# An expert stream in twelve slots of 1 MB in place of six of 2 MB

## The chip, the cores and the metric

The kernel runs on one core of one Trainium2 chip. The metric is the device time of one execution, in microseconds (us). Engines: PE (TensorE, matrix multiplication), DVE (VectorE), ACT (ScalarE), POOL (GpSimd) and SP (SyncE, which here only issues transfers), and 16 DMA engines that move data between HBM and the core's on-chip memory. An engine works off its own list of instructions in order, and waits on semaphores that other engines or landed transfers raise.

## What is computed

One layer of an encoder, over 512 prompt rows and 32 sample rows of width 1024, all in 32-bit floats. After a token mixer (attention and a gated convolution) comes a mixture of experts, which is what matters here:

```
for each row: its best of 8 groups, then its 2 best of 8 experts in that group     # 544 rows x 2 assignments, 64 experts
y_e = (silu(x_e @ w_gate[e]) * (x_e @ w_up[e])) @ w_down[e]                        # 1024 -> 512 -> 1024
out = x + gate2 * (weighted sum of a row's two y)
```

Every expert has 1024x512 + 1024x512 + 512x1024 floats, 6.3 MB; all 64 have 402.7 MB, and each is read from HBM once.

## The kernel before, in words

The first part of the program (up to about 765 us) computes the adaLN vectors, the projection, attention and convolution, the mix with `w_out`, and the router. The second part is the expert loop, and a short end adds the results.

Experts go in pairs (32 pairs). A block is 64 row places for each of a pair's two experts, so that one block fills 128 partitions. A pair with an expert that has more than 64 rows takes a second block with the same weights. There are 32 blocks in a first loop and, if needed, up to 16 in a second one; a table `oinfo`, made on the chip by the router part, tells for each block which pair's weights it needs (`O_LD`), and for each pair after how many blocks in all its weights are done with (`O_END`).

The weights of a pair lie in `ws`, 96 KB on each partition, seen as six slots of 2 MB (`ws2`, L289). `pair_src` (L286) says what goes into each: slots 0 to 3 are `gate` first half, `up` first half, `gate` second half, `up` second half (halves of the 1024 inputs), slots 4 and 5 the halves of `down`. A slot holds, on each partition and for each of the two experts, 2048 neighbouring floats of the source. Each slot has a semaphore `slot_ld` (raised by 16 when its transfer has landed) and a semaphore `slot_used` (raised by one by PE after its last matmul with it in a block).

- SP (L422 to L438) loads the first pair in three lots, spread over the mixer's end where memory of `ws` comes free. Then it runs a loop over the other 31 pairs: for each slot in order it waits until the slot has been used `done` times (L437) and issues the next pair's transfer into it (L438). All weights go through SP's one queue, in this order.
- PE (`block_of_pair`, L857) waits for the block's gathered and transposed rows, then takes slots 0 to 3 in order, waits for each (L865), and adds up `gate` in bank 0 and `up` in bank 1 (L869). It then transposes the next block's rows (`rows_transposed`, L841), transposes the hidden rows (`hidden_transposed`, L849), and takes slots 4 and 5 (L875 to L883).
- ACT (`hidden`, L1075) does the silu when slot 2 is used up, copies the next block's rows after slot 3, and half of the output after slot 5. DVE (`hidden`, L1391) multiplies after slot 3, copies the transposed hidden rows, and the other half of the output after slot 5.
- POOL (`gather_and_scatter`, L570) gathers rows two blocks ahead and scatters the output rows, by indirect transfers on its own queue.
- After the last block SP waits for the scattered rows (L441), loads them back, and ACT and DVE add them up (L1097, L1419).

In the trace a 32-bit matmul is two records, so a slot is 16 records of PE in a block: L869 has 64 for a block, L880 has 32.

Of the kernel before, what the change touches and what calls it, by code (L numbers as in the profile page):

```python
# [48 lines left out]
CAP = 64  # L49
# [34 lines left out]
def encoder_step(nc, ins, outs):  # L84
    g = ins
    y_p, y_s, nk_p, nv_p, ncv_p, nk_s, nv_s, ncv_s = outs
    with ExitStack() as ctx:
# [15 lines left out]
        def sem(name):  # L103
            return ctx.enter_context(nc.semaphore(name))
# [15 lines left out]
        ws = sb("ws", [P, 6, 4096])  # L120
        wflat = ws[:, :, :].rearrange("p s n -> p (s n)")
# [87 lines left out]
        def route(n):  # L209
# [52 lines left out]
        xT = region(o + 2 * D, D).rearrange("p (k n) -> p k n", k=KT8)  # L262
# [3 lines left out]
        hTm = region(o + 8 * D, DE).rearrange("p (k n) -> p k n", k=4)  # L266
# [8 lines left out]
        ps = ctx.enter_context(nc.psum_tensor("ps", [P, 8, 512], F32))  # L275
# [5 lines left out]
        wg2 = g["w_gate"][0].rearrange("(q e) (p k) n -> q p e (k n)", e=2, p=P)  # L281
        wu2 = g["w_up"][0].rearrange("(q e) (p k) n -> q p e (k n)", e=2, p=P)
        wd2 = g["w_down"][0].rearrange("(q e) (p k) n -> q p e (k n)", e=2, p=P)
        x_rows = [g["x_prompt"][0, P * t:P * t + P, :] for t in range(4)] + [g["x_sample"][0]]
        y_rows = [y_p[0, P * t:P * t + P, :] for t in range(4)] + [y_s[0]]
        pair_src = [lambda q: wg2[q, :, :, 0:2048], lambda q: wu2[q, :, :, 0:2048],  # L286
                    lambda q: wg2[q, :, :, 2048:4096], lambda q: wu2[q, :, :, 2048:4096],
                    lambda q: wd2[q, :, :, 0:2048], lambda q: wd2[q, :, :, 2048:4096]]
        ws2 = [ws[:, i, :].rearrange("p (e n) -> p e n", e=2) for i in range(6)]  # L289
        wi = [ws[:, 4 + i // 4, (i % 4) * 1024:(i % 4) * 1024 + 1024].rearrange("p (k n) -> p k n", k=KT8)  # L290
              for i in range(6)]

# [27 lines left out]
        wi_ld = [sem(f"wi_ld{i}") for i in range(6)]  # L320
        wo_ld = sem("wo_ld")
        bias_ld, g1_ld, mods_ld = sem("bias_ld"), sem("g1_ld"), sem("mods_ld")
        slot_ld = [sem(f"slot_ld{i}") for i in range(6)]
        router_ld = sem("router_ld")
        yc_ld = [sem(f"yc_ld{i}") for i in range(NTT)]

# [28 lines left out]
        route_cst, M_rdy, cum_mm, dest_rdy = (sem(n) for n in ("route_cst", "M_rdy", "cum_mm", "dest_rdy"))  # L355
        slot_mm, table_rdy, oinfo_rdy = sem("slot_mm"), sem("table_rdy"), sem("oinfo_rdy")

        slot_used = [sem(f"slot_used{i}") for i in range(6)]
        xg_ld = [sem(f"xg_ld{i}") for i in range(2)]
        mxT_mm, mxT_act, mxT_dve = (sem(n) for n in ("mxT_mm", "mxT_act", "mxT_dve"))  # L360
        xg_zero = sem("xg_zero")
# [32 lines left out]
        def _(sp):  # L394
# [25 lines left out]
            sp.dma_start(wo_at[1].rearrange("p (k n) -> p k n", n=D), w_out[:, 3:7, :]).then_inc(wo_ld, 16)  # L420
            sp.dma_start(wo_at[2], w_out[:, 7, :]).then_inc(wo_ld, 16)
            sp.wait_ge(ada_mm, 12)  # L422
            sp.dma_start(ws2[0], pair_src[0](0)).then_inc(slot_ld[0], 16)
            sp.wait_ge(proj_mm, 2 + 6 * NJ)
            sp.wait_ge(g1_ld, 32)
            sp.wait_ge(mods_ld, 16 * 7)
            for s in (2, 5):
                sp.dma_start(ws2[s], pair_src[s](0)).then_inc(slot_ld[s], 16)
            sp.wait_ge(mix_mm, NTT)
            for s in (1, 3, 4):  # L430
                sp.dma_start(ws2[s], pair_src[s](0)).then_inc(slot_ld[s], 16)
            sp.wait_ge(oinfo_rdy, 1)
            with sp.Fori(0, NPAIR - 1) as i:
                done = sp.value_load(oinfo[0:1, bass.ds(O_END + i, 1)], min_val=1, max_val=NBLK)
                for s in range(6):

                    sp.wait_ge(slot_used[s], done)  # L437
                    sp.dma_start(ws2[s], pair_src[s](i + 1)).then_inc(slot_ld[s], 16)  # L438

            stored = sp.value_load(oinfo[0:1, O_ST:O_ST + 1], min_val=16, max_val=16 * NBLK)  # L440
            sp.wait_ge(y_st, stored)  # L441
# [167 lines left out]
        def _(pe):  # L609
# [8 lines left out]
            for a in range(2):  # L618
                last = nc.tensor.transpose(ps[:, 6, P + P * a:2 * P + P * a], pastk[:, P * a:P * a + P], ident[:, :])
# [34 lines left out]
            for c in range(4):  # L654
                last = nc.tensor.transpose(ps[:, 6, P * c:P * c + P], modrow[:, c, :], ident[:, :])
# [29 lines left out]
            for t, (c0, rows, _) in enumerate(TILES):  # L685
                if t >= 2:
                    pe.wait_ge(v_rdy, t - 1)
                for k in range(KT8):
                    for part, (x, w) in enumerate(((hT_hi, wv_hi), (hT_hi, wv_lo), (hT_lo, wv_hi))):
                        last = nc.tensor.matmul(ps[0:rows, 4 + t % 2, 0:256], x[:, k, c0:c0 + rows], w[:, k, :],  # L690
                                                start=(k == 0 and part == 0), stop=(k == KT8 - 1 and part == 2))
# [14 lines left out]
            with pe.Fori(0, NJ) as j:  # L706
# [14 lines left out]
                for i, (hh, t) in enumerate(ITEMS):  # L721
                    c0, rows, _ = TILES[t]
                    k0, w0, n = window(t)
                    if i >= 2:
# [4 lines left out]
                                     start=True, stop=True).then_inc(s_mm, 1)  # L729
# [127 lines left out]
            def block_of_pair(i, blk, u):  # L857

                loaded = pe.value_load(oinfo[0:1, bass.ds(blk + O_LD, 1)], min_val=16, max_val=16 * NPAIR)
                pe.wait_ge(mxT_act, blk + 1)  # L860
                pe.wait_ge(mxT_dve, blk + 1)
                for c in range(2):
                    for m in range(2):
                        s = 2 * c + m
                        pe.wait_ge(slot_ld[s], loaded)  # L865
                        w = ws2[s].rearrange("p e (k n) -> p e k n", k=4)
                        for k in range(4):
                            for e in range(2):
                                last = nc.tensor.matmul(ps[CAP * e:CAP * e + CAP, m, :], xT[:, 4 * c + k, CAP * e:CAP * e + CAP],  # L869
                                                        w[:, e, k, :], start=(c == 0 and k == 0), stop=(c == 1 and k == 3))  # L870
                        last.then_inc(slot_used[s], 1)
                rows_transposed(i + u, 1 - u)
                hidden_transposed(blk)
                for c in range(2):
                    pe.wait_ge(slot_ld[4 + c], loaded)  # L875
                    w = ws2[4 + c].rearrange("p e (k n) -> p e k n", k=2)
                    for k in range(2):
                        for h in range(2):
                            for e in range(2):
                                last = nc.tensor.matmul(ps[CAP * e:CAP * e + CAP, 4 + h, :], hTm[:, 2 * c + k, CAP * e:CAP * e + CAP],  # L880
                                                        w[:, e, k, 512 * h:512 * h + 512],
                                                        start=(c == 0 and k == 0), stop=(c == 1 and k == 1))
                    last.then_inc(slot_used[4 + c], 1)  # L883

            rows_transposed(0, 0)
            pe.wait_ge(oinfo_rdy, 1)
# [14 lines left out]
        def _(act):  # L901
# [171 lines left out]
                nc.scalar.activation(xT[:, 0:4, :], ps[:, 2, :].rearrange("p (k n) -> p k n", k=4), ACT.Copy).then_inc(mxT_act, 1)  # L1073

            def hidden(blk, u):  # L1075
                act.wait_ge(slot_used[2], blk + 1)
                nc.scalar.activation(sg, ps[:, 0, :], ACT.Silu).then_inc(silu_rdy, 1)  # L1077
                act.wait_ge(slot_used[3], blk + 1)
                rows_out(blk + 1)
                act.wait_ge(slot_used[5], blk + 1)  # L1080
                act.wait_ge(y_dve, blk + 1)
                nc.scalar.activation(yb[:, u, 0:512], ps[:, 4, :], ACT.Copy).then_inc(y_act, 1)  # L1082

# [20 lines left out]
        def _(dve):  # L1104
# [285 lines left out]

            def hidden(blk, u):  # L1391
                dve.wait_ge(silu_rdy, blk + 1)
                dve.wait_ge(slot_used[3], blk + 1)
                V.tensor_tensor(hh_, sg, ps[:, 1, :], ALU.mult).then_inc(hm_rdy, 1)  # L1394
                rows_out(blk + 1)
                dve.wait_ge(hTm_mm, blk + 1)
                V.tensor_copy(hTm, ps[:, 6, :].rearrange("p (k n) -> p k n", k=4)).then_inc(hTm_rdy, 1)  # L1397
                dve.wait_ge(y_free, blk + 1)
                dve.wait_ge(slot_used[5], blk + 1)
                V.tensor_copy(yb[:, u, 512:D], ps[:, 5, :]).then_inc(y_dve, 1)  # L1400


# [61 lines left out]
```

## Time and profile before

| | |
|---|---|
| median of 3 runs | 1814.07 us (1812.19 to 1815.24) |
| span of the profiled execution | 1811.6 us |
| PE busy | 1470.8 us (81%) |
| DVE, ACT, POOL busy | 398.0, 269.1, 333.5 us |
| SP's queue (q1) | 119648 packets, 468.21 MB, 64.6% of 16 engines' span |
| all transfers | 491.27 MB, mean 271 GB/s |

The span runs from the first to the last instruction of the one profiled execution; the runs' times have some 2.5 us around it. "Busy" is a sum over stages with different limits; which engine sets the pace in a stage is read from the chain of waits. The page divides the span in 40 slices of 45.3 us.

### The profile page before, as it was taken

What the parts mean: (1) busy time and instruction counts of PE and PEld (TensorE: products, weight loads), DVE (VectorE), ACT (ScalarE), POOL (GpSimd) and SP (SyncE); (2) the same over time, 40 slices, a digit from 0 to 9 for tenths busy, and PEclk for the clock granted to TensorE, in tenths of its full rate; (3) what the DMA queues carried; (4) which work ended last, traced back from release to release, by engine and by line L of the source; (5) the groups of instructions that cost most, each with busy time, mean ns of one, the idle gap of its engine ahead of it and who ended that gap; (6) DMA issues with size and microseconds to landing.
All of it is one profiled execution on the core that took longest, in us unless ns stands there. A gap on an engine that the chain in (4) does not pass through costs nothing.

```text
span 1811.6 us, 21590 instructions
## 1 busy us (share of the span) xinstructions
PE 1470.8 (81%) x8206; PEld 836.3 (46%) x8207; DVE 398.0 (22%) x884; ACT 269.1 (15%) x544; POOL 333.5 (18%) x522
## 2 busy tenths in 40 slices
PE   3679999999999999299977878787777777799972
PEld 2678888788889745233322222222222222233320
DVE  1633433442442232611010101010101010011104
ACT  2312312323231212001000000000000000001001
POOL 2453434344241000101101010101010010101110
PEclk8787898799789998599999999999999999999996
DMA  9451331232130544097999999999999999866995
GB/s 324 129 150 49 99 104 52 87 110 92 54 109 24 194 145 165 8 379 324 420 420 420 421 421 420 421 421 420 420 420 420 420 417 411 355 270 281 420 421 210
DMA packets 135826, 491.27 MB, mean 271 GB/s; under 512 B 14188, under 2 KB 66188, under 8 KB 86108
## 3 DMA queue, kind: packets, MB, share of 16 engines
q1 hardware_dynamic: 119648, 468.21, 64.6%
q0 software_dynamic: 12624, 13.57, 2.4%
q10 hardware_dynamic: 3532, 9.21, 1.6%
q8 instruction: 14, 0.23, 0.1%
q14 instruction: 8, 0.07, 0.0%
HBM read 495.86 MB, written 25.50 MB: 288 GB/s over the span
## 4 chain that ended last, share of the span: by engine, by line
PE 43%; DMA 43%; DVE 7%; ACT 3%; issue 3%; SPq 1%; ACTq 0%; POOL 0%; DVEq 0%; POOLq 0%
DMA ws<-in_w_down 39%; PE ps L664 13%; PE ps L880 8%; PE ps L869 6%; PE ps L789 4%; PE ps L726 3%; PE ps L757 3%; ACT arena L1000 2%; DVE arena L1183 2%; DMA ws<-in_w_in 1%; PE ps L744 1%; DMA ws<-in_w_up 1%; PE ps L809 1%; PE ps L627 1%; DVE small L1206 1%
## 5 line engine op out<-in xcount | busy, mean ns | idle before, releaser
L869 PE MATMUL ps<-ws,arena 128*64 128x512 f32 x2240 | 519.4, 612 | 139.1 <-DMA ws<-in_w_gate 79.5
L869 PEld LDWEIGHTS ps<-ws,arena 128*64 128x64 f32 x2240 | 160.9, 140 | 495.5 <-issue 322.6
L664 PE MATMUL ps<-ws_r 128*128 128x274 f32 x1600 | 300.4, 308 | 9.7 <-issue 9.7
L880 PE MATMUL ps<-ws,arena 128*64 128x512 f32 x1120 | 253.8, 598 | 45.4 <-DVE arena L1397 30.3
L664 PEld LDWEIGHTS ps<-ws_r 128*128 128x128 f32 x1600 | 250.7, 205 | 16.4 <-issue 15.1
L376 POOL TENSOR_TENSOR held<-small 128x1 f32<-128x1 f32 x195 | 38.6, 201 | 1086.6 <-ACT arena L1082 631.4
L664 PE MATMUL ps<-arena_r,ws_r 128*128 128x274 f32 x800 | 176.9, 305 | 0.0
L880 PEld LDWEIGHTS ps<-ws,arena 128*64 128x64 f32 x1120 | 75.2, 136 | 199.8 <-issue 124.6
L1394 DVE TENSOR_TENSOR arena<-arena,ps 128x512 f32<-128x512 f32 x35 | 24.1, 688 | 632.8 <-PE ps L869 632.8
L664 PEld LDWEIGHTS ps<-arena_r,ws_r 128*128 128x128 f32 x800 | 137.0, 204 | 0.0
L507 POOL TENSOR_TENSOR ws_r<-ws,ws_r 128x1024 fp32r<-128x1024 f32 x48 | 117.5, 2449 | 3.8
L1077 ACT ACTIVATE arena<-ps 128x512 f32<-128x512 f32 x35 | 20.9, 597 | 430.3 <-PE ps L869 430.3
L1400 DVE COPY arena<-ps 128x512 f32<-128x512 f32 x35 | 24.2, 692 | 274.9 <-PE ps L880 274.9
L789 PE MATMUL ps<-ws,merged 128*128 128x512 f32 (+1 forms) x160 | 73.3, 621 | 0.0
L1082 ACT ACTIVATE arena<-ps 128x512 f32<-128x512 f32 x35 | 20.9, 598 | 326.6 <-DVE arena L1400 326.6
L757 PE MATMUL ps<-vcur,arena 128*128 128x64 f32 (+2 forms) x288 | 60.1, 344 | 11.2 <-ACT arena L1016 11.0
L757 PEld LDWEIGHTS ps<-vcur,arena 128*128 128x128 f32 (+2 forms) x288 | 52.1, 250 | 20.5 <-ACT arena L1016 13.6
L726 PE MATMUL ps<-kcur,arena 64*128 64x256 f32 (+2 forms) x160 | 51.4, 456 | 9.8 <-DVE arena L1185 9.2
L1000 ACT ACTIVATE arena<-arena,small 128x256 f32<-128x256 f32 (+2 forms) x80 | 36.5, 458 | 116.1 <-DVE small L1207 116.1
L846 PEld LDWEIGHTS ps<-ident,arena 128*128 128x128 f32 x288 | 35.5, 195 | 35.2 <-issue 28.4
L1073 ACT ACTIVATE arena<-ps 128x512 f32<-128x512 f32 x36 | 21.5, 598 | 202.3 <-PE ps L846 202.3
L505 POOL CAST ws_r<-ws 128x1024 fp32r<-128x1024 f32 x48 | 51.1, 1065 | 0.0
(254 smaller groups left out, 1123.8 us busy)
## 6 DMA issues: line engine op xcount, KB each, us to landing
ws<-in_w_gate SPq DMA_DIRECT2D x64, 2048.0 KB, 26.7
ws<-in_w_down SPq DMA_DIRECT2D x64, 2048.0 KB, 26.5
ws<-in_w_up SPq DMA_DIRECT2D x64, 2048.0 KB, 26.9
ws<-in_w_ada SPq DMA_DIRECT2D x12, 2048.0 KB, 8.8
ws<-in_w_in SPq DMA_DIRECT2D x48, 512.0 KB, 3.8
ws<-yc_dram SPq DMA_DIRECT2D x4, 1024.0 KB, 8.1
merged<-in_x_prompt SPq DMA_DIRECT2D x4, 512.0 KB, 5.7
biasq_dram<-bias_dram POOLq DMA_DIRECT2D x1, 2048.0 KB, 16.3
```

The source lines that it names most:

```text
L376: return eng.tensor_tensor(cell, epsc, epsc, ALU.add)
L505: pool.tensor_copy(wi_hi[i], wi[i]).then_inc(w_high, 1)
L507: pool.tensor_tensor(wi_lo[i], wi[i], wi_hi[i].bitcast(F32), ALU.subtract).then_inc(w_low, 1)
L664: last = nc.tensor.matmul(ps[:, 2 * buf + h, 0:HALF], w[:, k, :], x[:, k, HALF * h:HALF * h + HALF], start=(k == 0 and part == 0), stop=(k ...
L726: nc.tensor.matmul(ps[:, S_BANK[i % 2], 0:n], qT[HD * hh:HD * hh + HD, c0:c0 + P], kcur[HD * hh:HD * hh + HD, k0:k0 + n], start=True, stop ...
L757: last = nc.tensor.matmul(ps[0:rows, 6 + hh, HD * t:HD * t + HD], pT[0:m, i % 2, P * kk:P * kk + rows], vcur[0:m, tile, :], start=(kk == f ...
L789: last = nc.tensor.matmul(ps[0:rows, 2 * (t % 2) + h, 0:512], merged[:, k, c0:c0 + rows], wo[k][:, 512 * h:512 * h + 512], start=(k == 0), ...
L846: last = nc.tensor.transpose(ps[:, 2 + k // 4, P * (k % 4):P * (k % 4) + P], src[:, k, :], ident[:, :])
L869: last = nc.tensor.matmul(ps[CAP * e:CAP * e + CAP, m, :], xT[:, 4 * c + k, CAP * e:CAP * e + CAP], w[:, e, k, :], start=(c == 0 and k == ...
L880: last = nc.tensor.matmul(ps[CAP * e:CAP * e + CAP, 4 + h, :], hTm[:, 2 * c + k, CAP * e:CAP * e + CAP], w[:, e, k, 512 * h:512 * h + 512] ...
L1000: nc.scalar.activation(s_all[0:rows, i, w0:w0 + n], s_all[0:rows, i, w0:w0 + n], ACT.Exp, bias=negm[0:rows, i:i + 1], accum_out=den[0:rows ...
L1183: ch(V.reciprocal(rq, rq))
```

## The change

`ws` is seen as twelve slots of 1 MB in place of six of 2 MB. The slots take the same memory in the same order: new slots 2i and 2i + 1 are the halves of the old slot i. What lies in them is ordered anew: for each quarter of the 1024 inputs `gate`, then `up` (slots 0 to 7), then the four quarters of `down` (slots 8 to 11). Each slot has a transfer, a `slot_ld` and a `slot_used` of its own. SP issues twelve transfers for a pair, each behind its own wait; PE waits twelve times in a block and raises twelve semaphores. The matmuls are the same; those of `gate` and `up` now take turns after every 4 instructions in place of 8. ACT and DVE wait for slots 6, 7 and 11, which end at the same matmuls as 2, 3 and 5 did.

```diff
-        pair_src = [lambda q: wg2[q, :, :, 0:2048], lambda q: wu2[q, :, :, 0:2048],
-                    lambda q: wg2[q, :, :, 2048:4096], lambda q: wu2[q, :, :, 2048:4096],
-                    lambda q: wd2[q, :, :, 0:2048], lambda q: wd2[q, :, :, 2048:4096]]
-        ws2 = [ws[:, i, :].rearrange("p (e n) -> p e n", e=2) for i in range(6)]
+        pieces = [(w, c) for c in range(4) for w in (wg2, wu2)] + [(wd2, c) for c in range(4)]
+
+        def piece(s, q):
+            w, c = pieces[s]
+            return w[q, :, :, 1024 * c:1024 * c + 1024]
+
+        ws2 = [wflat[:, 2048 * i:2048 * i + 2048].rearrange("p (e n) -> p e n", e=2) for i in range(12)]
...
-            sp.dma_start(ws2[0], pair_src[0](0)).then_inc(slot_ld[0], 16)
+            for s in (0, 1):
+                sp.dma_start(ws2[s], piece(s, 0)).then_inc(slot_ld[s], 16)
...
-            for s in (2, 5):
-                sp.dma_start(ws2[s], pair_src[s](0)).then_inc(slot_ld[s], 16)
+            for s in (4, 5, 10, 11):
+                sp.dma_start(ws2[s], piece(s, 0)).then_inc(slot_ld[s], 16)
...
-            for s in (1, 3, 4):
-                sp.dma_start(ws2[s], pair_src[s](0)).then_inc(slot_ld[s], 16)
+            for s in (2, 3, 6, 7, 8, 9):
+                sp.dma_start(ws2[s], piece(s, 0)).then_inc(slot_ld[s], 16)
...
-                for s in range(6):
+                for s in range(12):
 
                     sp.wait_ge(slot_used[s], done)
-                    sp.dma_start(ws2[s], pair_src[s](i + 1)).then_inc(slot_ld[s], 16)
+                    sp.dma_start(ws2[s], piece(s, i + 1)).then_inc(slot_ld[s], 16)
...
-                for c in range(2):
+                for c in range(4):
                     for m in range(2):
                         s = 2 * c + m
                         pe.wait_ge(slot_ld[s], loaded)
-                        w = ws2[s].rearrange("p e (k n) -> p e k n", k=4)
-                        for k in range(4):
+                        w = ws2[s].rearrange("p e (k n) -> p e k n", k=2)
+                        for k in range(2):
                             for e in range(2):
...
-                for c in range(2):
-                    pe.wait_ge(slot_ld[4 + c], loaded)
-                    w = ws2[4 + c].rearrange("p e (k n) -> p e k n", k=2)
-                    for k in range(2):
-                        for h in range(2):
-                            for e in range(2):
...
+                for c in range(4):
+                    pe.wait_ge(slot_ld[8 + c], loaded)
+                    w = ws2[8 + c]
+                    for h in range(2):
+                        for e in range(2):
...
-                act.wait_ge(slot_used[2], blk + 1)
+                act.wait_ge(slot_used[6], blk + 1)
...
-                act.wait_ge(slot_used[3], blk + 1)
+                act.wait_ge(slot_used[7], blk + 1)
...
-                act.wait_ge(slot_used[5], blk + 1)
+                act.wait_ge(slot_used[11], blk + 1)
...
-                dve.wait_ge(slot_used[3], blk + 1)
+                dve.wait_ge(slot_used[7], blk + 1)
...
-                dve.wait_ge(slot_used[5], blk + 1)
+                dve.wait_ge(slot_used[11], blk + 1)
```

## Rows read from the trace of the kernel before

**Rows 1.** The page, 40 slices: what the DMA engines moved, GB/s.

```profile
GB/s 324 129 150 49 99 104 52 87 110 92 54 109 24 194 145 165 8 379 324 420 420 420 421 421 420 421 421 420 420 420 420 420 417 411 355 270 281 420 421 210
```

**Rows 2.** The page, the chain that ended last, shares by line.

```profile
DMA ws<-in_w_down 39%; PE ps L664 13%; PE ps L880 8%; PE ps L869 6%; PE ps L789 4%; PE ps L726 3%; PE ps L757 3%; ACT arena L1000 2%; DVE arena L1183 2%; DMA ws<-in_w_in 1%; PE ps L744 1%; DMA ws<-in_w_up 1%; PE ps L809 1%; PE ps L627 1%; DVE small L1206 1%
```

**Rows 3.** The chain in order of time: start us, us, what.

```profile
767.78 16.19 PE ps L869 x64
...
816.86 21.27 DMA ws<-in_w_down
...
838.17 3.65 PE ps L880 x16
841.83 13.73 PE ps L869 x64
...
888.45 23.35 DMA ws<-in_w_down
...
1565.91 27.98 DMA ws<-in_w_down
...
1597.58 13.73 PE ps L869 x64
...
1644.17 13.73 PE ps L869 x64
...
1681.23 21.90 DMA ws<-in_w_up
...
1775.60 3.68 PE ps L880 x16
```

**Rows 4.** SP's timeline: start us, us, engine, line, operation, tiles, count.

```profile
773.87 0.39 SPq L438 DMA_DIRECT2D ws<-in_w_gate  x1
777.13 0.39 SPq L438 DMA_DIRECT2D ws<-in_w_up  x1
...
845.46 0.38 SPq L438 DMA_DIRECT2D ws<-in_w_gate  x1
...
1601.21 0.38 SPq L438 DMA_DIRECT2D ws<-in_w_gate  x1
...
1647.80 0.38 SPq L438 DMA_DIRECT2D ws<-in_w_gate  x1
```

**Rows 5.** Stretches: us, busy time (records) per engine, PEclk, DMA share, GB/s.

```profile
765.00:773.90 8.90, 8.07 (x26) 3.69 (x28) 0.69 (x1) 1.88 (x2) 1.76 (x5) 0.59 0.23 63
836.00:845.50 9.50, 8.76 (x42) 2.76 (x40) 0.69 (x1) 0.60 (x1) 1.22 (x2) 1.00 0.06 22
...
1576.00:1594.00 18.00, 12.69 (x64) 4.74 (x64) 1.98 (x3) 1.20 (x2) 1.89 (x6) 1.00 0.26 103
...
1634.00:1648.00 14.00, 13.13 (x68) 5.26 (x66) 2.67 (x4) 2.48 (x3) 1.20 (x2) 1.00 0.04 11
```

**Rows 6.** The page, part 5 (silu) and part 6 (issues, us to landing).

```profile
L1077 ACT ACTIVATE arena<-ps 128x512 f32<-128x512 f32 x35 | 20.9, 597 | 430.3 <-PE ps L869 430.3
...
ws<-in_w_down SPq DMA_DIRECT2D x64, 2048.0 KB, 26.5
ws<-in_w_up SPq DMA_DIRECT2D x64, 2048.0 KB, 26.9
```

**Rows 7.** Queues in 602:606, 645:650 and 900:1400: packets, MB, share of 16 engines.

```profile
DMA packets 430, 1.70 MB, mean 424 GB/s; under 512 B 18, under 2 KB 18, under 8 KB 428
q1 hardware_dynamic: 430, 1.70, 103.2%
...
q1 hardware_dynamic: 276, 2.13, 100.6%
...
q1 hardware_dynamic: 27016, 208.31, 100.1%
q0 software_dynamic: 4752, 1.85, 1.4%
```

**Rows 8.** Issues of `w_ada`, 2 KB pieces: duration ns, min/median/max.

```profile
L402 SPq DMA_DIRECT2D ws<-in_w_ada x4: 392/2062/5293, 12.5 to 17.1; - x4
```

## Prediction of the time after the change

> **What bounds the kernel now.** I read the page's 40 slices first. The GB/s row splits the run at about slice 17 [rows 1]. Before it the engines mostly move under 200 GB/s. From there to the end it is about 420, with two soft places: slice 18 (324) and slices 34 to 36 (355, 270, 281). That second part is the expert loop. The chain by line [rows 2] puts 39% of the span on one kind of piece, the landing of `w_down`. The reader should see that this name is only the last slot of a pair: PE waits for the whole stream, and the stream's last piece has this name.
>
> The chain in order of time then says which engine sets the pace where [rows 3]. From 888.45 to 1593.9 every pair is the same, 23 times: PE multiplies some 3.7 us with the last slot, then 23 to 28 us pass until the next pair's last slot lands (the first and the last of the 23 stand there). Where a pair of experts has a second block (the same weights used twice), the chain runs over PE alone: 841.83 to 888.45, and 1597.58 to 1681.23. A block on PE alone is 23.3 us (two from 1597.58 to 1644.17), a pair of the stream 31 to 32 us (1565.91 to 1597.58 with its multiplication). So the stream bounds, and PE only where it has two blocks for one load.
>
> The third view is SP's timeline, which shows when slots are given back and reloaded [rows 4], beside the engines' share in four stretches [rows 5]. The stream stands still in four places: before 773.87 (63 GB/s), 836 to 845.5 (22 GB/s), 1576 to 1601 (103 GB/s up to 1594, no reload before 1601.21) and 1634 to 1648 (11 GB/s). Each of them ends when SP reloads slot 0, that is when PE has finished the first slot of a pair's last block. Outside these places the stream has no gap: SP has five transfers queued, since a transfer lands 26.5 to 26.9 us after its issue [rows 6] and moves in about 5 (2.1 MB at 420 GB/s).
>
> **Part 1: slots given back earlier.** Bytes, matmuls, copies and the order of all of them stay; a slot is 8 matmul records in place of 16, so PE needs half as long between a landing and giving the slot back. Where the stream is queued five deep, an earlier return is worth nothing: the queue hides it. It counts where the stream has run dry, and at the end.
> - Start. Block 0 begins at 767.78, slot 0 is reloaded at 773.87: 6.09 us for 16 records, against 3.43 warm (13.73 us for 64 records). The clock was 0.59 of full over this stretch [rows 5], and the block is 2.46 us longer than a warm one (16.19 against 13.73), all of it in the first slot. With half the cold records in the first eight, these take 2 x 1.72 = 3.4 us, and 2.5 us are saved (ends 1.7 and 3.0, all warm or evenly cold). From the reload on the stream is continuous to 836, so this shifts the landing at 838.13.
> - First dry place. Last landing 838.13, then 3.65 us of PE, then block 3's first slot, reload at 845.46. Both halve: (3.65 + 3.43) / 2 = 3.5 us.
> - Second and third. Last landing 1593.89, 3.65 us with the last slot (1.8 saved); then two blocks of 23.3 us on PE, unchanged, and the first slot of the second block of that pair, 1644.17 to the reload at 1647.80 (1.7 saved). The reload of 1601.21 also comes 3.5 us earlier, but is worth nothing: its stream is done by 1634 and waits. Together 3.5 us. What is late next is the stream from 1647.80 on, which is on the chain from 1681.23 to the end.
> - End. Last landing 1775.55, 3.68 us of PE before `yb` can be copied: 1.8 us saved.
> Sum 2.5 + 3.5 + 3.5 + 1.8 = 11.3 us less. For the halving to hold, the slot before the last must be worked off when the last lands: landings lie 31/12 = 2.6 us apart, a slot's work is 1.83. SP's next pointer load and waits are as before.
>
> **Part 2: shorter pieces.** This is the part of the change with a cost. Each row of a slot is one contiguous run of the source. It was 2048 floats, 8 KB, and becomes 1024 floats, 4 KB, so each engine gets 192 packets for a pair in place of 96. The trace holds both kinds [rows 7]. In 900 to 1400 queue 1 moved 208.31 MB, 25,429 pieces of 8 KB, in 100.1% of 16 engines over 500 us, 8008 us in all, 314.9 ns each. In 602 to 606 it moved nothing but `w_out`, pieces of 4 KB: 1.70 MB, 415 pieces, in 103.2% of 64 us: 66.0 us, 159.2 ns each. Two of these are 318.3 ns, 3.4 ns more than one long one. Per pair 96 x 3.4 = 0.33 us. Of the 31 reloaded pairs one (issued from 1601.21) lies under PE, 30 lie in stretches where the stream sets the pace: 9.8 us more.
> The ends of this term: nothing at all, since in 602 to 606 the stream moved 424 GB/s, and the expert stream moves 420 [rows 1] (the short stretch can't carry a gain: one 4 KB piece per engine at its edge is 4% of it); and 8.8 ns for each long piece, where I take the fastest 8 KB stretch, 645 to 650 (2.13 MB, 260 pieces in 80.5 us, 309.5 ns), against the 318.3: 96 x 30 x 8.8 = 25.3 us. I take the middle one, because the 900 to 1400 row is the stream concerned itself, beside the same work of PE.
> What the Trainium skill says, in "DMA: Bandwidth & Descriptors", section "SWDGE vs HWDGE vs iDMA": a load stream issued from SP in transfers of 1 MiB with 4 KiB rows moved 408.7 GB/s alone. That is this change's stream exactly, and speaks against it; an estimate by that page's figure, against the 420 of [rows 1], is 12.58 MB x 30 at the one rate and at the other, 25 us more, which would make this rival A below. The 4 us of `w_out` in this trace move 424 and don't agree, but are short.
>
> **Part 3: more transfers and waits.** Six more transfers per pair are six more semaphore packets on each engine. In 900 to 1400 queue 0 spent 1.4% of 8000 us, 112 us, on 4752 packets, of which 452 are 4 KB rows (1.85 MB) at 159 ns, 72 us; the other 4300 come to 9 ns. 30 x 6 x 9 ns = 1.7 us (ends 0 and 3). On SP an issue is 0.37 us; twelve are 4.5 us in 31, hidden by the wait for slots. The wait for a slot on PE, when it is there already, shows as no gap: 64 records take 13.73 us and the reloads are 3.3 us apart [rows 4]. With six more per block and at most the 0.04 us of the chain's "issue" pieces each, over three blocks on PE alone, up to 0.7 us; I take 0.4. Queued behind each wait are only that slot's matmuls. ACT and DVE wait for the slots with the same last matmul as before (6, 7 and 11 for 2, 3 and 5). The silu (597 ns [rows 6]) starts when `gate` is done and had 3.4 us of `up` beside it; it now has 1.7, still enough. The first pair's loads hold the same bytes behind the same waits, and have landed before the loop begins (slice 16, 725 to 770, moves 8 GB/s [rows 1]).
> Sum: 1811.6 - 11.3 + 9.8 + 1.7 + 0.4 = 1812.2 us of span. The runs shown have a median of 1814.07, 2.5 us above the profiled span; with it 1814.7.
>
> **The rivals.**
> - A. Short pieces cost nearly their full price (slower). An engine spends a fixed time on each packet that isn't hidden; the place is each of the 192 packets of a pair on the engine that lands last. At 8.8 ns for each long piece the sum is 1814.7 - 9.8 + 25.3 = 1830. It decides from 4.6 ns per long piece on (13.3 us). For it speaks the 309.5 ns of the free stretch; against it that the expert stream has 314.9 itself, so that some of the time isn't the packet's own. The page of the Trainium skill named above points to this case.
> - B. The stream is bound by bytes, whatever the pieces (faster). Then only parts 1 and 3 stand: 1814.7 - 9.8 = 1805, and 1802.7 with nothing for semaphores and waits. For it speak 424 against 420 GB/s; against it the 159.2 ns, which are more than half of 314.9.
> - C. The change doesn't do what it says: the last two slots of a pair land almost together, since the 16 engines drift apart. In 1576 to 1594 some work on for 18 us while the rest has nothing left. Then PE has 16 records behind the last landing as before, and 3 x 1.8 = 5.4 us of part 1 are lost: 1820. Against it: a landing is by the slowest engine, which takes its own packets in turn.
> - D. SP is held in its issues. With 2 KB pieces an issue took up to 5.3 us [rows 8], and twelve slots are 3072 queued pieces in place of 1536. But then the queue is full, which costs the stream nothing; where it is dry, it is empty. The price is the forecast's own, unless such an issue holds a refill; at one issue of 5.3 us in one of the three dry places 1820.
>
> **How the numbers follow.** A measurement of this kernel can tell about 0.2%, 3.6 us, from no change. Forecast 1814.7 with 0.40 (pieces at 6 to 13 us; its own range 1810.5 to 1817.7); A 0.30; B 0.24; C 0.04; D 0.02. Slower is A, C and D, 0.36; faster B, 0.24; the same 0.40. The range reaches to 1804.5, which leaves out the last of B, and to 1829, which leaves out the end of A: some 0.1 on each side.
>
> **What would show it.** In the profile after: queue 1 with some 49,000 packets more, and its share per MB over 900 to 1400, which is the price of a short piece directly (at 159.2 ns the rate is 416 GB/s); pairs some 0.35 us longer; 1.83 us of PE behind the last landing of a pair in place of 3.65; reloads 3.7 us after that landing in the first dry place in place of 7.3; block 0's first reload near 771.4. A pair longer by more than 0.5 us means A, by nothing B. The prediction is wrong if pieces of 4 KB behave otherwise in a long stream than in the 4 us of `w_out`.

## The result, and the profile after

The changed kernel took 1828.65 us (median of 8 runs, 1819.53 to 1829.95), the kernel before in runs beside it 1814.01 us (8 runs, 1805.11 to 1816.55). The ratio is 1.0085, with a 95% interval of 1.0065 to 1.0106: slower, where "within 0.2%" was the likeliest case and 1814.7 us the number. 1828.65 is inside the range, 0.35 us from its upper end, and near the 1830 of rival A.

Single runs of one kernel lie up to 19 us apart (the kernel before, beside z1 to z3: 1802.59 to 1821.50). Part of that has nothing to do with the experts: the first matmul of the expert loop starts anywhere from 759.7 to 769.8 us in the profiles below. So beside the runs I use the length of the expert loop in the profiled execution, from the first record of `gate` to the end of the last of `down` (PE's timeline). Before it is 1775.60 + 3.65 - 767.78 = 1011.5 us, after 1793.23 + 1.94 - 767.14 = 1028.0 us, 16.6 us more. Each loop is that of one profile. Two kernels of the same stream (after, and x4 below) differ by 0.1 us in it, and three others (before, x2, y1) by 0.2.

The page of after, what the DMA engines moved in 40 slices, and its packets, answer to [rows 1]:

```profile
GB/s 341 107 157 41 97 109 72 72 109 103 40 98 23 221 115 164 47 409 337 408 409 408 409 408 408 406 403 405 406 406 404 401 406 401 402 276 281 409 409 224
DMA packets 188051, 491.29 MB, mean 269 GB/s; under 512 B 17261, under 2 KB 69261, under 8 KB 187485
```

Where the stream has no gap the slices are 401 to 409, where they were 411 to 421. There are 52,200 packets more, and all but a few hundred are now under 8 KB.

The chain of after in order of time (start us, us, what), against [rows 3]:

```profile
767.14 15.98 PE ps L873 x64
...
819.02 18.86 DMA ws<-in_w_down
...
837.92 1.94 PE ps L883 x8
839.86 13.73 PE ps L873 x64
...
1591.54 18.55 DMA ws<-in_w_down
...
1610.13 1.94 PE ps L883 x8
```

and SP's timeline of after (start us, us), against [rows 4]:

```profile
771.03 0.39 SPq L442 DMA_DIRECT2D ws<-in_w_gate  x1
...
841.79 0.38 SPq L442 DMA_DIRECT2D ws<-in_w_gate  x1
...
1614.00 0.38 SPq L442 DMA_DIRECT2D ws<-in_w_gate  x1
...
1660.58 0.38 SPq L442 DMA_DIRECT2D ws<-in_w_gate  x1
```

Both halves of the change can be read here. Behind a pair's last landing PE has 1.94 us of work and not 3.65, and the stream restarts 3.9 us after it (837.88 to 841.79; 1610.09 to 1614.00) and not 7.3. But from the first dry place's reload to the second's it takes 1614.00 - 841.79 = 772.2 us, where it was 755.75 (845.46 to 1601.21), for the same 24 pairs and with 3.5 us less of PE in it.

The ledger of the loop, measured from its first record:

| stretch | before | after | PE's share of the difference | the stream's |
|---|---|---|---|---|
| start to first reload | 6.09 | 3.89 | -2.2 | |
| to the reload in the first dry place | 71.59 | 70.76 | -3.4 | +2.6 |
| to the reload in the second | 755.75 | 772.21 | -3.4 | +19.9 |
| to the reload in the third | 46.59 | 46.58 | 0 | |
| to the end of the last matmul | 131.45 | 134.59 | -1.7 | +4.8 |
| sum | 1011.5 | 1028.0 | -10.7 | +27.3 |

### The profile page after: what moved, and what is told of

Its sections match the earlier page's. It is cut to its first block, busy times and chain, and to the rows that moved or that the text cites. A ratio compares the mean times of both kernels' runs of the same rounds, so it can differ in the third digit from the quotient of the medians.

```text
span 1827.5 us, 22030 instructions
## 1 busy us (share of the span) xinstructions
PE 1480.0 (81%) x8206; PEld 821.9 (45%) x8207; DVE 399.5 (22%) x884; ACT 269.1 (15%) x544; POOL 332.8 (18%) x522
## 4 chain that ended last, share of the span: by engine, by line
SPq 43%; PE 36%; DVE 7%; DMA 6%; issue 5%; ACT 3%; ACTq 0%; POOL 0%; DVEq 0%; POOLq 0%
SPq L442 41%; PE ps L668 13%; PE ps L873 6%; PE ps L793 4%; DMA ws<-in_w_down 3%; PE ps L730 3%; PE ps L761 3%; PE ps L883 2%; ACT arena L1002 2%; DVE arena L1185 2%; DMA ws<-in_w_in 1%; PE ps L748 1%; PE ps L813 1%; PE ps L631 1%; DVE small L1208 1%
## 5 line engine op out<-in xcount | busy, mean ns | idle before, releaser
L873 PE MATMUL ps<-ws,arena 128*64 128x512 f32 x2240 | 528.0, 603 | 149.6 <-DMA ws<-in_w_gate 77.4
L873 PEld LDWEIGHTS ps<-ws,arena 128*64 128x64 f32 x2240 | 146.2, 137 | 529.2 <-issue 243.4
L883 PE MATMUL ps<-ws,arena 128*64 128x512 f32 x1120 | 254.4, 598 | 42.3 <-DVE arena L1399 30.2
L883 PEld LDWEIGHTS ps<-ws,arena 128*64 128x64 f32 x1120 | 74.6, 136 | 197.9 <-issue 109.3
L1079 ACT ACTIVATE arena<-ps 128x512 f32<-128x512 f32 x35 | 20.9, 597 | 522.3 <-PE ps L873 522.3
L1084 ACT ACTIVATE arena<-ps 128x512 f32<-128x512 f32 x35 | 20.9, 598 | 324.2 <-DVE arena L1402 324.2
L761 PEld LDWEIGHTS ps<-vcur,arena 128*128 128x128 f32 (+2 forms) x288 | 52.3, 251 | 20.5 <-ACT arena L1018 13.6
L730 PE MATMUL ps<-kcur,arena 64*128 64x256 f32 (+2 forms) x160 | 51.8, 457 | 10.7 <-DVE arena L1187 10.0
L850 PE MATMUL ps<-ident,arena 128*128 128x128 f32 x288 | 42.5, 292 | 6.8 <-DMA arena<-h_dram,cur 6.8
## 6 DMA issues: line engine op xcount, KB each, us to landing
ws<-in_w_gate SPq DMA_DIRECT2D x128, 1024.0 KB, 18.5
ws<-in_w_up SPq DMA_DIRECT2D x128, 1024.0 KB, 19.1
ws<-in_w_down SPq DMA_DIRECT2D x128, 1024.0 KB, 19.1
biasq_dram<-bias_dram POOLq DMA_DIRECT2D x1, 2048.0 KB, 16.6
```

The lines of the kernel that those rows point to most:

```text
L730: nc.tensor.matmul(ps[:, S_BANK[i % 2], 0:n], qT[HD * hh:HD * hh + HD, c0:c0 + P], kcur[HD * hh:HD * hh + HD, k0:k0 + n], start=True, stop ...
L761: last = nc.tensor.matmul(ps[0:rows, 6 + hh, HD * t:HD * t + HD], pT[0:m, i % 2, P * kk:P * kk + rows], vcur[0:m, tile, :], start=(kk == f ...
L850: last = nc.tensor.transpose(ps[:, 2 + k // 4, P * (k % 4):P * (k % 4) + P], src[:, k, :], ident[:, :])
```

## The experiments

Two theories stand at the start. P: every piece (one contiguous run, one packet) has a fixed price, whatever its length; the 27.3 us are the price of 96 more per pair. Its rivals put the loss into something else that came with twelve slots: the number of transfers and waits (Q), the fuller queue and SP held in its issues (H, later D). The measured numbers of all runs (a ratio is to runs of the kernel before in the same series, the loop and the rate are from the one profile):

| kernel | ratio to before (95%) | loop us | GB/s in 900 to 1400 |
|---|---|---|---|
| before | | 1011.5 | 420 |
| after | 1.0085 (1.0065 to 1.0106) | 1028.0 | 407 |
| x1, 6 slots, pieces 4 KB | 1.0135 (1.0092 to 1.0178) | 1036.5 | 406 |
| x2, 6 slots, 12 transfers, 8 KB | 0.9979 (0.9958 to 1.0001) | 1011.3 | 420 |
| x3, after, given back in twos | 1.0097 (1.0064 to 1.0131) | 1030.5 | 406 |
| x4, after, at most 5 queued | 1.0074 (1.0046 to 1.0103) | 1028.2 | 405 |
| y1, before, at most 2 queued | 0.9991 (0.9966 to 1.0017) | 1011.4 | 412 |
| y2, after, at most 3 queued | 1.0097 (1.0066 to 1.0128) | 1026.5 | 402 |
| y3, 6 slots, pieces 2 KB | 1.0444 (1.0412 to 1.0476) | 1086.9 | 383 |
| y4, 6 slots, pieces 16 KB | 1.0060 (1.0040 to 1.0080) | 1022.0 | 423 |
| z1, unequal slots, same pieces | 1.0007 (0.9984 to 1.0029) | 1013.0 | 419 |
| z3, z1 with a small last slot | 1.0021 (0.9998 to 1.0043) | 1014.4 | 417 |
| z2, no rows moved | one run, 1775.64 us | 980.3 | 420 |
| w1, rows spread | 0.9953 (0.9929 to 0.9976) | 1001.0 | 420 |

**x1 and x2: the length of a piece alone.** Both have the six slots of before and fill each with two transfers of 1 MB, one for each expert. They differ in where a run is cut, and so in where its second half lands in the slot:

```diff
 x2
+            def fill(s, q):
+                for e in range(2):
+                    sp.dma_start(ws2[s][:, e, :], pair_src[s](q)[:, e, :]).then_inc(slot_ld[s][e], 16)
 x1
-        ws2 = [ws[:, i, :].rearrange("p (e n) -> p e n", e=2) for i in range(6)]
+        ws2 = [ws[:, i, :].rearrange("p (h e n) -> p h e n", h=2, e=2) for i in range(6)]
...
+                    sp.dma_start(ws2[s][:, :, e, :], pair_src[s](q)[:, e, :].rearrange("p (h n) -> p h n", h=2)).then_inc(slot_ld[s][e], 16)
```

> Six slots of 2 MB as before, given back and waited for as before; each is filled by two transfers of 1 MB, one for each expert, and every contiguous run of 8 KB is cut into two pieces of 4 KB. Theory P (price per piece): after shows the stream at 409 GB/s in place of 420 with pieces of 4 KB, 0.9 to 1.0 us more per pair; over 30 pairs 28 us, none of it won back, since the slots are coarse: 1842 us, and 409 GB/s in the stream. Theory Q (the cost comes with twelve small slots and their waits, SP held in its issues, PE's turns): 1814 to 1816 us and 420 GB/s.

> Six slots of 2 MB as before, but each is filled by two transfers of 1 MB (one for each expert), with pieces of 8 KB as before. Against x1 only the length of the pieces differs; against before only the number of transfers and of semaphore packets. Theory P: 1815.5 us (1.7 us for semaphores, at 9 ns each), 420 GB/s. Theory Q: half of the price comes with the number of transfers, 1825 us or more and under 415 GB/s.

Queue 1 in 900 to 1400 (packets, MB, share of 16 engines), x1, then x2:

```profile
q1 hardware_dynamic: 52246, 201.44, 101.3%
```

```profile
q1 hardware_dynamic: 28605, 208.30, 100.1%
```

x2 has twelve transfers and the 1600 more semaphore packets, and its loop is 1011.3 us, that of before. So the number of transfers costs nothing that shows, and the 1.7 us that I took for it were too many. x1 has the same transfers with shorter pieces, and its loop is 25.3 us longer. That is 25.3 / (96 x 30) = 8.8 ns for each further piece. The source runs of x1 are still 8 KB of neighbouring memory, read as two pieces, so it isn't the place of the reads either. Q falls. In device time x1 took 1837.67 us, where P gave 1842 and Q 1816 at most; x2 took 1808.54 beside a kernel before of 1812.39, where P gave 1815.5. After has the same pieces as x1 and is 8.5 us shorter: that is what the finer slots are worth as a whole, read without any model of the dry places.

**y3 and y4: the same price at other lengths.** y3 is x1 with `h=4` and so pieces of 2 KB. y4 gives each slot one matrix of one expert:

```diff
 y4
-        pair_src = [lambda q: wg2[q, :, :, 0:2048], lambda q: wu2[q, :, :, 0:2048],
...
+        pair_src = [lambda q, w=w, e=e: w[q, :, e, :] for w in (wg2, wu2, wd2) for e in range(2)]
...
+                for m in range(2):
+                    for e in range(2):
+                        pe.wait_ge(slot_ld[2 * m + e], loaded)
+                    for k in range(8):
+                        for e in range(2):
```

> As x1 (six slots, twelve transfers), with every run cut into pieces of 2 KB. x1 against x2 gave 25.2 us in the expert loop for 96 more pieces per engine and pair over 30 pairs, 8.75 ns for each. Theory P (a fixed price for each piece): 192 pieces more, 50 us more than x1, loop 1087 us, 1888 us in all, stream near 386 GB/s. Rival (the price is one of 4 KB against 8 KB, such as where in memory a read begins, and not of the number): under 20 us more than x1.

> Six slots of 2 MB, each with one matrix of one expert, so that a run is 16 KB; PE waits for both experts' slots before it multiplies (32 records) and gives both back at the end. Theory P, if a packet can be 16 KB: 48 pieces less per engine and pair, 48 x 30 x 8.75 ns = 12.6 us less stream, near 426 GB/s; the slots are twice as coarse: 3.4 to 3.7 us more at the start, at the first dry place twice, at the last again twice and at the end, 21 us in all; 1814 - 12.6 + 21 = 1822 us. If a packet ends at 8 KB: 420 GB/s and 1835 us.

Queue 1 in the same stretch, y3, then y4:

```profile
q1 hardware_dynamic: 95713, 190.09, 103.7%
```

```profile
q1 hardware_dynamic: 14401, 209.79, 99.1%
```

y3's loop is 50.4 us longer than x1's for 192 pieces more per engine and pair, again 8.8 ns each; its median is 1888.57 us, where 1888 was expected. A packet can be 16 KB, as the packet count of y4 shows (209.79 MB in 14,401 packets). The median of y4 is 1821.0 us where 1822 was expected. Its loop is 10.6 us longer than before; the coarser slots cost 3.3 us at the first reload (9.40 in place of 6.09), 6.9 at each of the two places where a landing and a restart are on the chain, and 3.4 at the end, 20.5 us. So its stream is 9.9 us shorter, 6.9 ns for each of the 48 pieces saved. This figure is less firm than the other two: the 20.5 us are reckoned, and the rate of y4 falls to 378 GB/s in places of 900 to 1400 where that of before stays at 417 or more, so that the coarse slots may have cost more. P is shown, by x1 against x2 and by y3, for 2 to 8 KB; at 16 KB the sign and the order fit.

**x4, y1 and y2: is it the full queue?** In after SP is held in its issues; the durations of one issue (ns, min/median/max) of after, and of x4:

```profile
L442 SPq DMA_DIRECT2D ws<-in_w_up x124: 372/2307/5266, 772.8 to 1764.1; - x124
```

```profile
L445 SPq DMA_DIRECT2D ws<-in_w_up x124: 372/373/387, 775.7 to 1772.6; - x124
```

The edit lets SP wait for an earlier landing before it issues; y1 does the same to the kernel before, with two transfers of 2 MB, and y2 is x4 with three:

```diff
 x4
+                here = sp.value_load(oinfo[0:1, bass.ds(done + (O_LD - 1), 1)], min_val=16, max_val=16 * NPAIR)
+                there = sp.value_load(oinfo[0:1, bass.ds(done + O_LD, 1)], min_val=16, max_val=16 * NPAIR)
                 for s in range(12):
...
                     sp.wait_ge(slot_used[s], done)
+                    sp.wait_ge(slot_ld[(s + 7) % 12], here if s < 5 else there)
```

> The changed kernel, but SP issues a transfer only when the one five places earlier has landed, so that at most five of 1 MB (1280 pieces) are queued, in place of about eight with SP held for 2.3 us in its issues. Theory P: the price is the piece's own, the stream stays at 409 GB/s: 1829 us, some us more if five are too few to cover a landing. Rival H (a full queue or SP's hold slows the stream): SP's issues are back at 0.37 us and the stream at 420 GB/s, 1802 to 1806 us.

> The kernel before (six slots, pieces of 8 KB), but SP issues a transfer only when the one two places earlier has landed: at most two of 2 MB, 512 pieces, are queued in place of five. In both kernels a piece takes some 5 ns more in the long stream than in the first 10 us after a dry place (8 KB: 314.9 against 309.5 ns). Theory D (the 5 ns come from a deep queue): they go, stream at 427 GB/s, 1800 us. Theory P (they come with the long stream itself): 420 GB/s and 1812 to 1816 us, later if two are too few.

> The changed kernel with at most three transfers of 1 MB queued (768 pieces), 7.5 us of stream. Theory D (deep queue): a piece of 4 KB takes 159 ns in place of 164.7, stream at 419 GB/s, 1807 us. Theory P: as after and as with five, 407 GB/s, 1826 to 1830 us.

With at most five queued SP isn't held once, and the loop is 1028.2 us, as in after. With three it is 1026.5, and before with two is 1011.4, as before. H and D fall: these queue depths make no difference beyond some 1.5 us of the loop. y1 showed something not asked for. Its stream moves 412 GB/s on average in place of 420, and its loop is no longer. So the mean rate of 16 engines isn't what sets the pace (below).

**x3: is part 1 what it was taken for?** PE gives back in twos, in the changed kernel:

```diff
 x3
+                                if m == 1 and k == 1 and e == 0:
+                                    last.then_inc(slot_used[s - 1], 1)
-                        last.then_inc(slot_used[s], 1)
+                        if m == 1:
+                            last.then_inc(slot_used[s], 1)
```

> The changed kernel (twelve transfers, landings waited for one by one, pieces of 4 KB), but PE gives the slots back in twos, after 16 matmul records as before; the silu starts as in the changed kernel. Theory of part 1: the return is half a slot later at the three refills that stand on the chain, 2.5 + 1.7 + 1.7 = 5.9 us more than after: 1834.5 us. Rival (part 1 was not worth its 11.3 us, and the price of a piece is near the 4.8 ns of the forecast's margin): no difference from after, 1828.6 us.

By the runs it can't be told from after: 1.0097 and 1.0085, with intervals that overlap. In its profile the restarts are later than after's by 2.1 us at the start and by 4.0 us at the second and third dry place (its reloads are at 6.02, 850.8 and 897.4 us of the loop, those of after at 3.89, 846.9 and 893.4), and the loop ends 2.5 us later. That is the sign and the order of the 5.9 us expected, but less, and one profile each doesn't settle the rest. The whole of part 1 has the better evidence (x1 against after, 8.5 us, and the rows of the dry places).

**z1 and z3: can the gain be had without the price?** Here the slots are unequal, in units of 4 KB of a run, and the number of pieces is that of before (z1) or 16 more (z3):

```diff
 z1
+        SLOTS = [(0, 0, 1), (1, 0, 2), (0, 1, 3), (1, 2, 2), (2, 0, 2), (2, 2, 2)]    # matrix, first unit, units
 z3
+        SLOTS = [(0, 0, 1), (1, 0, 2), (0, 1, 3), (1, 2, 2), (2, 0, 2), (2, 2, 1), (2, 3, 1)]
```

> The kernel before with the same number of pieces (96 per engine and pair) but slots of unequal size: gate 1 MB (runs of 4 KB), up 2 MB, gate 3 MB (runs of 12 KB), up 2, down 2, down 2. Only the first slot of a pair is fine, so that the stream can restart after 8 records in place of 16. Theory P with part 1: the restarts come 2.2, 1.7 and 1.7 us earlier (the start and the first and the last dry place; the second slot is given back at 5.4 us, before the first transfer has moved), nothing at the end: expert loop 1011.5 - 5.6 = 1005.9 us, stream at 420 GB/s, 1808 us. Rival: the price is one of any run of 4 KB and a run of 12 KB brings nothing back: 1/12 of the stream at 27 us, 2.3 us more: 1008.2 us.

> As z1, and the last slot (down) in two of 1 MB with runs of 4 KB: 16 pieces more per engine and pair. Theory P: 16 x 30 x 8.75 ns = 4.2 us of price; won are 1.8 us each behind the landings before the first and second dry place and at the end, 5.3 us: expert loop 1.1 us shorter than z1's, 1004.8 us. Rival: the return half a slot earlier is worth nothing at the end of a pair: 4.2 us longer than z1.

z1 is no faster (1.0007), and its loop is 1.5 us longer, where 5.6 shorter was expected. It did restart earlier, but by less than that: its third dry place ends at 877.6 us of the loop against 880.0 before. It lost 4.0 us after that. The last pieces of its chain (start us, us, what):

```profile
1735.04 24.92 DMA ws<-in_w_gate
...
1760.00 11.37 PE ps L871 x40
...
1773.84 7.11 PE ps L884 x32
```

and the last stretch with its granted clock (us, then PE, PEld, DVE, ACT, POOL busy, PEclk, DMA share, GB/s):

```profile
1760.00:1782.00 22.00, 20.07 (x84) 7.02 (x84) 2.67 (x4) 1.37 (x3) 1.94 (x6) 0.88 0.54 223
```

The slot of 3 MB holds PE up. When it lands, 24 + 16 + 32 records are still to do, and they last longer than what is left of the stream. PE was busy for only 5.3 of the 12 us before it landed. The granted clock is then 0.88 over the 22 us and 0.77 in the first 11.4 of them, in which 40 records take 11.4 us in place of 8.6. A large slot in the middle moved the wait from `down` to `gate`. z3 shows the price of its pieces (its second restart is 3.4 us later than z1's) and wins 2.0 us of that back at the end: 1.4 us longer than z1 in all, where 1.1 us shorter was expected. Neither theory's number holds, because both reckoned with `down` as the last to be late.

**z2: what the gathered rows cost.** Two things asked for an experiment: that a piece takes 5 ns more in the long stream than in a short one, and that the mean rate doesn't set the pace.

```diff
 z2
-                ch(pool.tensor_copy(cur[:, u:u + 1], toki[:, bass.ds(blk + AHEAD, 1)]))
+                ch(pool.tensor_copy(cur[:, u:u + 1], toki[:, NBLK:NBLK + 1]))
-                ch(pool.tensor_copy(cur[:, 2:3], dsti[:, bass.ds(blk, 1)]))
+                ch(pool.tensor_copy(cur[:, 2:3], dsti[:, NBLK:NBLK + 1]))
```

> The kernel before, with every gathered and scattered row out of bounds, so that no row moves on the software queue (its semaphore packets stay); the final sum reads other rows. It leaves out the gathering and scattering of the experts' rows. Theory G (the 5 ns that a piece of the long stream takes over the 309.5 ns of a short one come from these rows, or from the engines falling out of step through them): 309.5 ns and 427 GB/s in the stream, a pair at 29.6 us. Theory S (they belong to a long stream): 314.9 ns and 422 GB/s, and only the rows' own time goes, 0.4 to 0.9 us per pair.

Queues in 900 to 1400, z2:

```profile
q1 hardware_dynamic: 27221, 209.89, 100.9%
q0 software_dynamic: 4785, 0.02, 0.6%
```

z2 leaves out the gathering and scattering of the rows. 25,622 pieces of 8 KB in 8072 us are 315.0 ns, reckoned as the 314.9 of the prediction: the 5 ns stay, and theory S holds for them. But S gave a pair 0.4 to 0.9 us, and the loop is 980.3 us, 31.2 us shorter, 1.0 us for each of 30 pairs, while the engines still move 420 GB/s. A pair now takes 30.0 us, which is what its 12.58 MB take at 420 GB/s; before, at the same mean rate, it took 31 to 32. Rows that are 1% of the bytes [rows 7] cost 3% of the loop. Their own bytes explain little of it: the 420 GB/s of before include them, and the weights alone moved 208.31 MB in the 500 us against 209.89 here, 0.8%, an estimate of 7 us over 30 pairs.

How the stream ends before the second dry place shows where the time goes. Two neighbouring stretches of 4 us in z2, around the last landing at 1561.3 (us, then PE, PEld, DVE, ACT, POOL busy, PEclk, DMA share, GB/s):

```profile
1556.00:1560.00 4.00, 3.13 (x18) 1.39 (x18) 1.29 (x2) 0.60 (x1) 0.00 (x0) 1.00 1.01 420
1560.00:1564.00 4.00, 3.80 (x18) 1.06 (x16) 0.00 (x0) 0.00 (x0) 0.00 (x0) 1.00 0.10 39
```

All engines stop together, within about 1 us. In the kernel before they don't; its share falls over some 18 us up to the landing at 1593.9:

```profile
1572.00:1576.00 4.00, 3.60 (x16) 1.06 (x16) 0.00 (x0) 0.00 (x0) 0.00 (x0) 1.00 0.93 383
1576.00:1580.00 4.00, 1.55 (x10) 0.63 (x10) 0.00 (x0) 0.00 (x0) 1.89 (x6) 1.00 0.38 162
...
1584.00:1588.00 4.00, 4.00 (x22) 1.52 (x18) 0.47 (x1) 0.00 (x0) 0.00 (x0) 1.00 0.17 73
1588.00:1592.00 4.00, 3.14 (x19) 1.60 (x19) 1.50 (x3) 0.60 (x1) 0.00 (x0) 1.00 0.11 47
```

A share of 0.11 is the work of about two of 16 engines.

**w1: the same rows, in other places.** A block has 64 places per expert and an expert has some 17 rows (1088 / 64), which fill the first places. If the engine that carries a row depends on its place, a few engines carry all rows, and a slot has landed only when they are done. The edit is in the table that gives a row its place:

```diff
 w1
-            pool.iota(iota128, [[1, P]], base=0, channel_multiplier=0, allow_small_or_imprecise_dtypes=True).then_inc(route_cst, 1)
+            for e in range(2):
+                pool.iota(iota128[:, CAP * e:CAP * e + CAP], [[4, 2], [1, 4], [8, 2], [16, 4]], base=CAP * e,
+                          channel_multiplier=0, allow_small_or_imprecise_dtypes=True).then_inc(route_cst, 1)
```

> The kernel before (six slots of 2 MB, pieces of 8 KB), but the rows of an expert take the 64 places of its half block in another order, so that the few rows that it has are spread over the places and with them over the DMA engines that carry them. Same result, one iota more. Without any rows the expert loop was 980.3 us in place of 1011.5, though the stream moved 420 GB/s in both. Theory E (a slot lands when its slowest engine is done, and the rows all lay with the same few engines): evenly spread, 1088 rows gathered and scattered are 136 packets per engine at 161 ns, 22 us, of which 2 lie under PE: loop 1000 us, 1803 us in all, and no engine works on alone for 18 us before the second dry place. Rival R (a row costs the stream the same wherever it lies): 1011 us, 1814 us in all.

The stretch before the second dry place's landing, before (again from [rows 5]: 0.26 of the engines busy, 103 GB/s) and w1:

```profile
1562.00:1580.00 18.00, 13.18 (x64) 4.99 (x66) 1.98 (x3) 1.19 (x2) 1.88 (x6) 1.00 0.64 264
```

Now the engines stay closer together: 264 GB/s in the last 18 us, and in 1568 to 1572, some 7 us before the landing at 1579.3, 0.82 of the engines are still busy. The loop is 1001.0 us (1000 expected), the runs 1802.71 us, 0.9953 with an interval of 0.9929 to 0.9976. This beats both kernels, with six slots and pieces of 8 KB. The rows cost 31 us, of which the mean rates explain 7, the engines end together without them, and moving them to other places gives a third of the time back. Together with y1, this is what a stream does whose slowest engine sets the pace, and not what rival R expects. Which engine carries which place I did not see; the trace shows the engines only together.

## Why the prediction was wrong, point by point

- **What bounds the kernel** held: the stream, and PE in the two double blocks. "Outside these places the stream has no gap" held too, but it hid that the pace is that of the slowest engine.
- **Part 1** held: 11.3 us forecast, 10.7 in the ledger (start 2.2 for 2.5; first dry place 3.4 for 3.5; second and third 3.4 for 3.5; end 1.7 for 1.8), and 8.5 by x1 against after.
- **Part 2** is the step that failed, the price of a short piece, put at 9.8 us and measured at 25.3 (x1 against x2): "Two of these are 318.3 ns, 3.4 ns more than one long one", with "I take the middle one, because the 900 to 1400 row is the stream concerned itself". It set pieces of 4 KB from 4 us of a short stretch against pieces of 8 KB from 500 us of the long stream. But both lengths are recorded about 5 ns longer per piece in the long stream. Pieces of 8 KB are 309.5 and 314.4 ns (27,016 packets less 1587 of semaphores at 9 ns), pieces of 4 KB 159.2 and 164.1. That is the case which the prediction itself named as the one in which it is wrong. The short stretches against each other give 318.3 - 309.5 = 8.8 ns, which was the upper end of the term, and x1 and y3 measured 8.8. The two rows of after on which the 164.1 rests (900 to 1400):

```profile
q1 hardware_dynamic: 52283, 201.56, 101.3%
q0 software_dynamic: 4608, 1.70, 1.3%
```

  49,209 pieces in 8104 us less 28 of semaphores. The term was 9.8 us; with 8.8 ns it is 25.3, and the ledger has 27.3 for it and the semaphores together. The 8.8 come from the loops and not from these durations: inside the long stream the same subtraction gives 2 x 164.1 - 314.4 = 13.8 ns, which is too much. Queue 1 has 101.3% of the engines' span there, so recorded times of packets overlap in part and don't add up to time. The rate of the first full slices does fit: at 408.5 GB/s a pair takes 30.8 us, at 420 30.0, about 9 ns for each long piece.
- **Part 3**: semaphores and transfers were put at 1.7 us and cost none in x2. (The some 49,000 packets more that were forecast are the pieces alone; with 3072 of semaphores they are the 52,200.) Silu, waits and SP's issues cost nothing that shows.
- **Rival A** came out, with its mechanism and price: 1830 forecast, 1828.65 measured. Its place, the engine that lands last, agrees with w1, but no trace shows single engines. Its chance of 0.30 was too low: the reason against it ("some of the time isn't the packet's own") is, as after shows, true of both lengths. That 1828.65 still lies inside the stated range is luck and not the forecast's merit, since the upper end was set to leave out the end of A. The page of the Trainium skill that spoke for it, "DMA: Bandwidth & Descriptors", section "SWDGE vs HWDGE vs iDMA", has 408.7 GB/s for such a stream, and this trace agrees: 408 and 409 in the first full slices of after, 401 to 406 in most later ones.
- **Rival B** (bound by bytes) is excluded by x1. **C** didn't happen: the work behind the last landing is 1.94 us, at the second dry place too. But the drift of the engines that it named is what z2 and w1 found to cost time, in the kernel before as well. **D** happened and cost nothing: SP was held for 2.3 us in its issues, and without that (x4) the time is the same. The forecast had it at that.
- "A pair longer by more than 0.5 us means A": pairs are 0.8 us longer.

## What to carry to other kernels

A transfer's price is in its pieces, not in its size: halving transfers is free only if the contiguous runs stay as long (12 transfers of 8 KB runs cost nothing that shows, 4 KB runs 25 us of the 1011). Before a row of one stretch is set against a row of another, look whether both are in the same condition; a difference of two rows needs the same length of stream on both sides, and where a queue has more than 100% of the engines' span, durations of packets are not time. Where a stream has no gap, ask whether the 16 engines end together: here small transfers into always the same places of a tile cost more than their bytes, and a permutation of the places gave what the finer slots did not.

## What the runs showed of the hardware that I had not expected

- A piece costs some 9 ns beyond its bytes: 8.8 ns between 8, 4 and 2 KB, and, less firmly, 6.9 between 16 and 8 KB. The stream moved 423, 420, 406 and 383 GB/s with 16, 8, 4 and 2 KB.
- In the long stream a piece is recorded 5 ns longer than in a stretch of some us, with 8 KB (314.4 against 309.5) and with 4 KB (164.1 against 159.2). Shorter queues didn't take it away (y1 318.5, y2 165.6), nor did the absence of the rows (z2). What makes these 5 ns stays open.
- Two transfers of 2 MB, or three of 1 MB, queued were enough here: with them the loop was no longer than with five or about seven (y1, y2), though the mean rate fell to 412 and 402 GB/s.
- With twelve transfers of 4 KB pieces SP is held in its issues: one of `up` took 2.3 us in the median, and a transfer landed 18.5 to 19.1 us after its issue. With at most five queued (x4) an issue took 0.37 us in the median and 0.40 at most.
- 1088 rows of 4 KB, gathered and scattered, cost 31 us of the loop while the mean rate stayed at 420 GB/s, and 10 us of it went when the rows lay in other places. With the rows the engines' last work before a dry place was spread over 18 us, without them over about 1 us.
